# Output weights stored per partition and requested behind the last transform table, first output tiles begun with the attention's half of their channels

## The chip, the cores and the metric

The kernel runs on the 8 cores of one Trainium2 chip, the same program on each with its own data. The metric is the device time in microseconds of the slowest core. A core has TensorE (PE in the profile, its weight loads PEld), VectorE (DVE), ScalarE (ACT), GpSimd (POOL) and SyncE (SP), each with an instruction queue of its own, and 16 DMA engines that all queues share.

## The reference

One encoder layer is applied to two inputs, `x_prompt` (2 x 4096 tokens) and `x_sample` (4 x 2048), with 2048 channels:

```python
h = _rmsnorm(x, rms_gain)
proj = jnp.einsum('bsd,de->bse', h, w_in)
q, k, v, g_a, u_f, g_f = jnp.split(proj, [A, 2 * A, 3 * A, 4 * A, 4 * A + F], axis=-1)
...
attn = _dilated_attention(q, k, v).reshape(B, S, A)
attn = attn * jax.nn.silu(g_a.astype(jnp.float32))
four = _fourier_mix(u_f, w_fourier) * jax.nn.silu(g_f.astype(jnp.float32))
mix = jnp.concatenate([attn, four], axis=-1).astype(x.dtype)
return x + jnp.einsum('bse,ed->bsd', mix, w_out)
```

A and F are 1024: 8 attention heads of 128 channels, and 4 Fourier groups of 256. The Fourier branch takes the real part of a 2-D transform over positions and a group's channels, then a linear map per group. What matters here is the end: the gated outputs of both branches stand side by side in 2048 channels and go through one output projection, `w_out` (2048 x 2048), whose result is added to `x`.

## The kernel before

Each core computes 2048 tokens of output. It goes through four stages, one after the other on TensorE.

1. Projections: tokens by `w_in`, in bf16. The results go to DRAM (keys, values, queries, both gates, and the Fourier branch's rows `US`).
2. Attention, head by head. GpSimd multiplies each head's result with its gate into `mixA` (8 blocks of 128 channels by 2048 tokens); the last block is done some microseconds after TensorE has left this stage.
3. Fourier transforms in four passes, `i` = 0 to 3 (`pe_transform`, line 1030), with tables of cosines and sines that are loaded from `dft`. `TB[0]` serves pass 0 and `TB[1]` pass 1; a third table is loaded into `TB[0]` for passes 2 and 3 once pass 0 has used it (SyncE waits for the eighth transform, `s_T`). Passes 0 and 1 read `urO`, passes 2 and 3 `urE`, each 2 MB in rows of 1 KB. A pass has four groups; ScalarE copies each transform from its bank `pt` to `te` and `to`, the middle channels go through bank `px` (line 1047) and one more small copy into `to`, and two maps per group (`pe_maps`, lines 1061 and 1062) follow, each a step behind its transform. VectorE multiplies each map's result with the gate that lies in `mixF` (line 1464).
4. Output projection: 64 tiles of 128 tokens by 512 columns, column group by column group. A tile is 16 matmuls over the channels, the first 8 from `mixA`, the other 8 from `mixF`, into one of four banks `py` (line 1110), which stand where the transforms' banks `pt` stood. VectorE adds `x` (`xr`) and evicts to `yo` (line 1471), and SyncE stores. Tile n waits for the eviction of tile n - 4.

The weights of a column group are in `wo0` to `wo3`, 2 MB of bf16 each. GpSimd requests them, since the DMA casts f32 to bf16, in two halves per group (`pool_load_wo`). `w_out` lies in DRAM as the reference has it, [2048, 2048], and a half is 256 columns wide, so every piece read is 1 KB long and every piece written 512 bytes. The input weights `w_in` are stored per partition by the host: a load reads 16 KB for each partition without a gap. `wo0` is requested when the attention's last products are under way, `wo1` and `wo2` after the last `mixA` product, `wo3` after pass 1 has ended, since it lies over the second table and `urO`.

The transfers that SyncE requests in this part, in order: the second table, `urE`, `XT`, four tiles of `xr`, the third table. Each queue hands its transfers on in order. GpSimd's queue is q0 in the profile (software_dynamic), SyncE's is q1 (hardware_dynamic).

TensorE's program is written out by hand: transforms and maps as above, then the last map, then a wait for all 32 products into `mixF`, then the 64 output tiles. The names of the waits: `s_Tev` counts copies out of `pt`, `s_mixF` products into `mixF`, `s_mixA` products into `mixA`, `s_yo` evictions of output tiles, `d_TB[0]` landings in `TB[0]` (16 per transfer), `d_wo[g]` those of `wo`.

Of the kernel before, what the change touches and what calls it, by code (L numbers as in the profile page):

```python
# [10 lines left out]
F32 = mybir.dt.float32  # L11
# [5 lines left out]
DM = 2048  # L17
# [270 lines left out]
def build(debug=False):  # L288
    nc = bass.Bass("TRN2", target_bir_lowering=False)

    def D(name, shape, dt, kind="ExternalInput"):
        return nc.dram_tensor(name, shape, dt, kind=kind).ap()
# [7 lines left out]
    qg = D("qg", [128, 1], F32)  # L300
    kg = D("kg", [128, 1], F32)
    w_f = D("w_f", [4, 256, 256], F32)
    w_out = D("w_out", [DM, DM], F32)
    ident_d = D("ident", [128, 128], BF16)
    ones_d = D("ones", [128, 128], BF16)
    onesf_d = D("onesf", [128, 128], F32)
# [14 lines left out]
    with ExitStack() as st:  # L321
        sem = lambda name: st.enter_context(nc.semaphore(name))

        def SB(stack, name, shape, dt):
            return stack.enter_context(nc.sbuf_tensor("sb_" + name, shape, dt))
# [7 lines left out]
        def PSn(stack, name, n, shape, dt):  # L333
            return [PS(stack, "%s%d" % (name, i), shape, dt) for i in range(n)]
# [47 lines left out]
        with ExitStack() as sM:  # L382
            mixA = SB(sM, "mixA", [128, 8, NT], BF16)
# [22 lines left out]
            with ExitStack() as s2:  # L406
                TB = [TB0, SB(s2, "TB1", [128, 16, 512], BF16)]
                urO = SB(s2, "urO", [128, 16, 512], BF16)
                wo1 = SB(s2, "wo1", [128, 16, 512], BF16)
                wo2 = SB(s2, "wo2", [128, 16, 512], BF16)  # L410
                gap(s2, "ot", 5120)
                mixF = SB(s2, "mixF", [128, 8, NT], BF16)
                urE = SB(s2, "urE", [128, 16, 512], BF16)
                wo0 = SB(s2, "wo0", [128, 16, 512], BF16)
# [11 lines left out]
            with ExitStack() as s2:  # L426
                gap(s2, "TB1", 16384)
                wo3 = SB(s2, "wo3", [128, 16, 512], BF16)
                py = PSn(s2, "py", 4, [128, 512], F32)
# [14 lines left out]
        d_TB = [sem("d_TB%d" % i) for i in range(2)]  # L444
# [6 lines left out]
        d_wo = [sem("d_wo%d" % i) for i in range(4)]  # L451
# [45 lines left out]
        s_mixA = sem("s_mixA")  # L497
# [6 lines left out]
        s_Tev = sem("s_Tev")  # L504
# [3 lines left out]
        s_mixF = sem("s_mixF")  # L508
        s_py = sem("s_py")
        s_yo = sem("s_yo")  # L510
# [240 lines left out]
        def pool_program(h):  # L751
            h.wait_ge(d_xq[2], 16)
            pool_load_unit(h, 0)
            h.wait_ge(d_xq[3], 16)
            for u in range(1, 4):
                pool_load_unit(h, u)
            h.memset(zs[:], 0.0)
            for t in (tP, tM):
                m = h.memset(t[:], 0.0)
            m.then_inc(s_zero, 1)  # L760
            for n in range(N_IT + 2):
                for u in LOADS_AT.get(n, []):
                    if u < 6:
                        h.wait_ge(s_acc, n)
                    pool_load_unit(h, u)
                if n == 14:
                    h.dma_start(out=wn[:], in_=w_n.rearrange("p (c e) -> p c e", c=16)).then_inc(d_wn, 16)
                if n == FIRST_QK + 16:
                    h.wait_ge(s_h, 4 * N_XB)
                    h.dma_start(out=wfb[:], in_=w_f.rearrange("g (c p) e -> p g c e", p=128)).then_inc(d_wf, 16)  # L770
                if n >= 2 and ITEMS[n - 2].qk:
                    pool_rotate(h, ITEMS[n - 2])

            for hd in range(8 + 1):
                if hd == 1:
                    h.wait_ge(s_acc, N_IT)
                    h.wait_ge(s_evD, N_EV["dve"])
                    h.wait_ge(s_evA, N_EV["act"])
                    for o in range(NO):
                        h.wait_ge(d_ot[o], 16 * OT_STORES[o])  # L780
                    h.memset(xr0[:], 0.0).then_inc(s_XR, 1)
                if hd == 8:

                    h.wait_ge(s_pv, 8 * N_BLOCKS)
                    h.wait_ge(s_nD, 28)
                    pool_load_wo(h, 0)
                    h.memset(zp[:], 0.0).then_inc(s_zz, 1)
                    h.wait_ge(s_zz, 1)
                    h.wait_ge(s_zev, 17)
                    h.tensor_copy(out=zp[:, :, 0:100:32], in_=zs[:]).then_inc(s_zp, 1)  # L790
                if hd < 8:
                    h.wait_ge(d_hq[hd % 2], 16 * (hd // 2 + 1))
                    if hd == 0:
                        h.wait_ge(s_rot, N_QK)
                    if hd >= 1:
                        h.wait_ge(s_sc, N_BLOCKS * hd)
                    h.tensor_copy(out=q16[:].rearrange("p (r m) -> p r m", r=16),
                                  in_=qT[hd % 2][:].rearrange("p (m r) -> p r m", r=16)).then_inc(s_q16, 1)
                if hd >= 1:
                    h.wait_ge(s_nD, 4 * hd)  # L800
                    h.wait_ge(d_ga, 16 * hd)
                    h.tensor_tensor(out=mixA[:, hd - 1, :], in0=accN[(hd - 1) % 2][:], in1=gaT[:],
                                    op=ALU.mult).then_inc(s_mixA, 1)
            h.wait_ge(s_mixA, 8)
            pool_load_wo(h, 1)
            pool_load_wo(h, 2)
            h.wait_ge(s_T, 16)
            pool_load_wo(h, 3)

        def pool_load_wo(h, g):  # L810
            for hh in range(2):
                c0 = 512 * g + 256 * hh
                h.dma_start(out=(wo0, wo1, wo2, wo3)[g][:, :, 256 * hh:256 * hh + 256],
                            in_=w_out[:, c0:c0 + 256].rearrange("(c p) n -> p c n", p=128)).then_inc(d_wo[g], 16)

# [235 lines left out]
        def pe_maps(h, i, g):  # L1053
            h.wait_ge(s_Tev, 8 * i + 2 * g + 2)
            h.wait_ge(s_TXev, 4 * i + g + 1)
            for half in range(2):
                n = 8 * i + 2 * g + half
                if n >= 3:
                    h.wait_ge(s_mixF, n - 2)
                cols = slice(128 * half, 128 * half + 128)  # L1060
                h.matmul(pm[n % 3][:], lhsT=Gm[:, g, 0, cols], rhs=te[g][:], start=True, stop=False)
                h.matmul(pm[n % 3][:], lhsT=Gm[:, g, 1, cols], rhs=to[g][:], start=False, stop=True).then_inc(s_map, 1)

        def pe_program(h):
            h.wait_ge(d_c, 112)
            pe_proj(h)

            h.wait_ge(d_mk, 16)
            for n in range(8 * N_BLOCKS + 3):
                if n < 8 * N_BLOCKS:  # L1070
                    pe_scores(h, n // N_BLOCKS, n % N_BLOCKS)
                if n == 3:
                    h.wait_ge(s_ln, N_QK)
                    h.wait_ge(s_zev, 17)
                if n >= 3:
                    pe_values(h, (n - 3) // N_BLOCKS, (n - 3) % N_BLOCKS)

            pe_channel_maps(h)
            for i in range(4):
                if i == 0:  # L1080
                    h.wait_ge(d_ur[0], 16)
                if i == 2:
                    h.wait_ge(d_ur[1], 16)
                    h.wait_ge(d_XT, 16)
                    h.wait_ge(d_XR, 16)
                if i < 3:
                    h.wait_ge(d_TB[i % 2], 16 * (i // 2 + 1))
                for g in range(4):
                    pe_transform(h, i, g, 0)
                    pe_transform(h, i, g, 1)  # L1090
                    if g == 0:
                        if i >= 1:
                            pe_maps(h, i - 1, 3)
                        pe_middle_channels(h, i)
                    else:
                        pe_maps(h, i, g - 1)
            pe_maps(h, 3, 3)

            h.wait_ge(s_mixF, 32)
            h.wait_ge(s_Tev, 32)  # L1100
            h.wait_ge(s_mixA, 8)
            for n in range(64):
                g, t = n // 16, n % 16
                wt = (wo0, wo1, wo2, wo3)[g]
                if t == 0:
                    h.wait_ge(d_wo[g], 32)
                if n >= 4:
                    h.wait_ge(s_yo, n - 3)
                for c in range(16):
                    m = h.matmul(py[n % 4][:], lhsT=(mixA if c < 8 else mixF)[:, c % 8, 128 * t:128 * t + 128],  # L1110
                                 rhs=wt[:, c, :], start=c == 0, stop=c == 15)
                    if c == 15:
                        m.then_inc(s_py, 1)

# [356 lines left out]
        with nc.Block(no_gpsimd_drain=True) as block:  # L1473
            block.tensor(pe_program)
            block.scalar(act_program)
            block.vector(dve_program)
            block.gpsimd(pool_program)
            block.sync(sp_program)
# [117 lines left out]
def make_in_maps(x_prompt, x_sample, rms_gain, w_in, q_norm_gain, k_norm_gain, w_fourier, w_out):  # L1596
# [19 lines left out]
        qg=np.ascontiguousarray(q_norm_gain[0].reshape(128)[order].reshape(128, 1)),  # L1616
        kg=np.ascontiguousarray(k_norm_gain[0].reshape(128)[order].reshape(128, 1)),
        w_f=np.ascontiguousarray(w_fourier[0]),
        w_out=np.ascontiguousarray(w_out[0]),
        ident=ident, ones=ones, onesf=np.ones((128, 128), dtype=np.float32),  # L1620
    )
    zeros = np.zeros((NT, DM), dtype=np.float32)
# [2 lines left out]
    for c in range(8):  # L1625
# [16 lines left out]
        m = dict(shared)  # L1642
# [21 lines left out]
```

## Time and profile before

| | |
|---|---|
| median of 3 runs | 1384.86 us (1383.49 to 1385.12) |
| the profiled execution's own time | 1386.36 us |
| its span, slowest core (core 0) | 1384.8 us |
| spans of the other cores | 1372.7 to 1384.3 us |
| TensorE busy, core 0 | 1294.2 us (93% of the span) |
| VectorE, ScalarE, GpSimd busy | 802.2, 547.3, 303.5 us |
| bytes moved by DMA, core 0 | 205.44 MB, mean 148 GB/s |

The time is that of the slowest core, and the rest of the profile is of that core where no other is named. The span runs from a core's first instruction to its last; what lies around it is in the run's own time. The output projection takes about the last 227 us of the span, the transforms some 74 us before it, and the attention the stretch before these. Times are microseconds from the span's start. Matmuls are pipelined: a row's length for one matmul (0.38 us) is longer than the distance to the next one's start. A granted clock of 1.00 in the profile is the higher of TensorE's two levels, 2.4 GHz; 0.5 is the lower, 1.2 GHz.

### The profile page before, as it was taken

To read this page: it belongs to the slowest core of one execution; us is meant where nothing else is said; L and a number is where in the kernel's file an instruction comes from. 1 tells how busy PE (TensorE), PEld (TensorE's weight loads), DVE (VectorE), ACT (ScalarE), POOL (GpSimd) and SP (SyncE) were. 2 spreads that over 40 slices of the span, in tenths; PEclk is the share of its full clock that TensorE was granted. 3 is DMA by queue.
4 is the path that set the end of the run, shared out by engine and by line. 5 is a ranking of instruction groups with operands and counts; after the bars stand their busy time and mean duration, and the time that the engine had idled before them with its cause. 6 is when DMAs were issued, how large, how long until landed. Compare 5 with 4: busy or idle time off the path is not lost.

```text
span 1384.8 us, 22415 instructions; the slowest of 8 cores (1372.7 to 1384.8 us)
## 1 busy us (share of the span) xinstructions
PE 1294.2 (93%) x6838; PEld 629.5 (45%) x6838; DVE 802.2 (58%) x1144; ACT 547.3 (40%) x967; POOL 303.5 (22%) x220
## 2 busy tenths in 40 slices
PE   0789989999999999999999989889999988999998
PEld 0334434444444444444444434366666533444443
DVE  5367679979897322788850388856767434111111
ACT  3344524455453513444431434467878531000000
POOL 1000000000000002677750367724242400000000
PEclk9979999999999999999999999999999999999999
DMA  9956494424243954342345521186558799555454
GB/s 198 259 173 187 160 285 134 162 66 160 62 164 103 214 128 111 73 99 73 77 110 136 143 86 40 37 239 194 170 173 293 174 196 148 154 137 169 148 157 139
DMA packets 129973, 205.44 MB, mean 148 GB/s; under 512 B 9538, under 2 KB 99396, under 8 KB 119108
## 3 DMA queue, kind: packets, MB, share of 16 engines
q1 hardware_dynamic: 108708, 169.92, 39.2%
q0 software_dynamic: 21152, 34.10, 16.2%
q8 instruction: 61, 1.00, 0.3%
q14 instruction: 52, 0.43, 0.1%
HBM read 187.74 MB, written 50.33 MB: 172 GB/s over the span
## 4 chain that ended last, share of the span: by engine, by line
PE 78%; DMA 7%; DVE 6%; issue 3%; SPq 3%; ACT 2%; POOL 1%; DVEq 0%; ACTq 0%; POOLq 0%
PE ps_pacc L851 31%; PE ps_py L1110 16%; PE ps_pacc L847 10%; PE ps_pacc L876 8%; PE ps_pnum L997 3%; PE ps_pden L999 2%; PE ps_psc L962 2%; PE ps_psc L958 2%; DMA sb_TB<-dft 2%; DMA VR<-sb_ot 2%; PE ps_pt L1030 1%; DMA sb_wbf<-w_in 1%; DMA sb_xq<-x_t 1%; PE ps_pss L941 1%; PE ps_pacc L863 1%
## 5 line engine op out<-in xcount | busy, mean ns | idle before, releaser
L851 PE MATMUL ps_pacc<-sb_hTa,sb_wbf 128*128 128x512 bf16 x2048 | 458.3, 382 | 12.4 <-DVE sb_ot L1404 6.8
L851 PEld LDWEIGHTS ps_pacc<-sb_hTa,sb_wbf 128*128 128x128 bf16 x2048 | 201.5, 98 | 258.4 <-issue 20.6
L1471 DVE TENSOR_TENSOR sb_yo<-ps_py,sb_xr 128x512 f32<-128x512 f32 x64 | 44.3, 692 | 180.0 <-PE ps_py L1110 165.3
L1229 ACT ACTIVATE sb_PT<-ps_psc 128x512 bf16<-128x512 f32 x192 | 111.0, 595 | 49.7 <-PE ps_psc L962 49.1
L726 POOL DMA_DIRECT2D sb_wbf<-w_in x24 | 13.2, 554 | 531.3 <-PE ps_pacc L851 379.3
L1110 PE MATMUL ps_py<-sb_wo,sb_mixA 128*128 128x512 bf16 x512 | 122.5, 383 | 2.9 <-DVE sb_mixF L1464 2.9
L1264 DVE TENSOR_TENSOR sb_xacc<-sb_xacc,sb_sqb 128x512 f32<-128x512 f32 x140 | 96.9, 692 | 47.4 <-ACT sb_sqb L1124 35.1
L749 POOL TENSOR_TENSOR sb_ot<-sb_t 64x512 bf16<-64x512 f32 x80 | 101.9, 1274 | 93.5 <-DVE sb_t L1416 93.1
L746 POOL TENSOR_TENSOR sb_t<-sb_ot,sb_cosT 64x512 f32<-64x512 bf16 x80 | 111.5, 1394 | 46.4 <-DVE sb_ot L1404 46.2
L1110 PE MATMUL ps_py<-sb_wo,sb_mixF 128*128 128x512 bf16 x512 | 121.1, 379 | 0.0
L1168 ACT CAST sb_ot<-ps_pacc 128x512 bf16<-128x512 f32 x80 | 46.8, 585 | 162.9 <-PE ps_pacc L847 90.7
L1161 ACT ACTIVATE sb_sq<-ps_pacc 128x512 bf16<-128x512 f32 x80 | 47.8, 597 | 160.2 <-PE ps_pacc L851 160.2
L847 PE MATMUL ps_pacc<-sb_wbf,sb_hTa 128*128 128x512 bf16 x448 | 102.9, 391 | 4.9 <-DVE sb_hTa L1281 4.5
L1124 ACT ACTIVATE sb_sqb<-sb_xq 128x512 f32<-128x512 f32 x160 | 87.7, 619 | 40.3 <-DMA sb_xq<-x_t 38.1
L1416 DVE TENSOR_TENSOR sb_t<-sb_ot,sb_sinT 32x512 f32<-32x512 bf16 x80 | 93.9, 1173 | 1.1
L1415 DVE TENSOR_TENSOR sb_t<-sb_ot,sb_sinT 32x512 f32<-32x512 bf16 x80 | 84.5, 1057 | 2.5
L958 PE MATMUL ps_psc<-sb_mk,sb_ident 128*128 128x512 bf16 x192 | 74.7, 389 | 6.8 <-DVE sb_ot L1404 4.7
L1404 DVE SCALAR_TENSOR_TENSOR sb_ot<-ps_pacc,sb_kg_t,sb_rs 128x512 bf16<-128x512 f32 x48 | 36.0, 751 | 76.9 <-ACT sb_rs L1205 76.9
L1110 PEld LDWEIGHTS ps_py<-sb_wo,sb_mixA 128*128 128x128 bf16 x512 | 50.3, 98 | 64.3 <-issue 4.7
L1110 PEld LDWEIGHTS ps_py<-sb_wo,sb_mixF 128*128 128x128 bf16 x512 | 50.2, 98 | 60.9 <-issue 0.8
L1170 ACT ACTIVATE sb_ot<-ps_pacc 128x512 bf16<-128x512 f32 x64 | 37.5, 595 | 97.4 <-PE ps_pacc L851 86.1
L847 PEld LDWEIGHTS ps_pacc<-sb_wbf,sb_hTa 128*128 128x128 bf16 x448 | 44.5, 100 | 64.7 <-issue 16.1
(128 smaller groups left out, 1771.0 us busy)
## 6 DMA issues: line engine op xcount, KB each, us to landing
sb_xq<-x_t SPq DMA_DIRECT2D x40, 1024.0 KB, 10.6
sb_wbf<-w_in POOLq DMA_DIRECT2D x24, 1024.0 KB, 11.5
sb_xr<-x_own SPq DMA_DIRECT2D x64, 256.0 KB, 3.7
y<-sb_yo SPq DMA_DIRECT2D x64, 256.0 KB, 3.1
VR<-sb_ot SPq DMA_DIRECT2D x64, 128.0 KB, 2.1
sb_xq<-w_u SPq DMA_DIRECT2D x8, 1024.0 KB, 9.3
KS<-sb_ot SPq DMA_DIRECT2D x64, 128.0 KB, 2.3
sb_kT<-KS SPq DMA_DIRECT2D x8, 1024.0 KB, 7.3
```

The source lines that it names most:

```text
L746: h.tensor_tensor(out=t1[p][:], in0=ot[it.ot][0:64, :], in1=cosT[:, tsl], op=ALU.mult).then_inc(s_t1, 1)
L749: h.tensor_tensor(out=ot[it.ot][0:64, :], in0=t1[p][:], in1=t2[p][:], op=ALU.add).then_inc(s_rot, 1)
L847: m = h.matmul(pacc[a][:].rearrange("p (u e) -> p u e", u=2), lhsT=src[:, c, 128 * it.tile:128 * it.tile + 128], rhs=wbf[:, s0:s0 + 2, c, ...
L851: m = h.matmul(pacc[a][:], lhsT=wbf[:, sl, c, 128 * it.sub:128 * it.sub + 128], rhs=src[:, c, :], start=c == 0, stop=c == 15)
L876: m = h.matmul(acc.rearrange("p (u e) -> p u e", u=2), lhsT=lhsT(c), rhs=wbf[:, side:side + 2, c, :], start=c == 0, stop=c == 15)
L958: h.matmul(psc[n % NPS][:], lhsT=ident[:], rhs=mk[:, block["mask"]:block["mask"] + 512], start=True, stop=False)
L1110: m = h.matmul(py[n % 4][:], lhsT=(mixA if c < 8 else mixF)[:, c % 8, 128 * t:128 * t + 128], rhs=wt[:, c, :], start=c == 0, stop=c == 15)
L1124: h.activation(out=sqb[m % NSQ][:], in_=xq[x_slot(n)][:, m % 4, :], func=AF.Square).then_inc(s_xs, 1)
L1229: h.activation(out=PT[n % NP][:], in_=psc[n % NPS][:], func=AF.Exp, scale=ATT_SCALE).then_inc(s_pt, 1)
L1264: h.tensor_tensor(out=xacc[:], in0=xacc[:], in1=sqb[m % NSQ][:], op=ALU.add).then_inc(s_xh, 1)
L1415: h.tensor_tensor(out=t2[it.q % NS][0:32, :], in0=ot[it.ot][32:64, :], in1=sinT[32:64, tsl], op=ALU.mult)
L1416: h.tensor_tensor(out=t2[it.q % NS][32:64, :], in0=ot[it.ot][0:32, :], in1=sinT[0:32, tsl], op=ALU.mult).then_inc(s_t2, 1)
```

## The change

`w_out` is stored by the host as [4, 128, 8192]: for each column group and each partition the 16 channel blocks' 512 columns, one behind the other. A half of a group is now 8 channel blocks (16 KB for each partition), and a load reads them without a gap. GpSimd waits for the third table's landing before it requests `wo1`, `wo2` and, behind them, `wo3`; `wo0` is requested where it was. TensorE takes the attention's halves (channels 0 to 7) of output tiles 0 and 1 ahead of the last map, those of tiles 2 and 3 behind it, then waits for `mixF`, then takes the other halves of the four tiles, and then tiles 4 to 63 as before. The wait for all copies out of `pt` becomes one per bank.

```diff
-    w_out = D("w_out", [DM, DM], F32)
+    w_out = D("w_out", [4, 128, 16 * 512], F32)
...
+            h.wait_ge(d_TB[0], 32)
             h.wait_ge(s_mixA, 8)
             pool_load_wo(h, 1)
             pool_load_wo(h, 2)
...
         def pool_load_wo(h, g):
             for hh in range(2):
-                c0 = 512 * g + 256 * hh
-                h.dma_start(out=(wo0, wo1, wo2, wo3)[g][:, :, 256 * hh:256 * hh + 256],
-                            in_=w_out[:, c0:c0 + 256].rearrange("(c p) n -> p c n", p=128)).then_inc(d_wo[g], 16)
+                h.dma_start(out=(wo0, wo1, wo2, wo3)[g][:, 8 * hh:8 * hh + 8, :],
+                            in_=w_out[g, :, 4096 * hh:4096 * hh + 4096].rearrange("p (c n) -> p c n", c=8)
+                            ).then_inc(d_wo[g], 16)
...
+            h.wait_ge(s_mixA, 8)
+            h.wait_ge(d_wo[0], 32)
+            for n in range(2):
+                pe_out(h, n, range(8))
             pe_maps(h, 3, 3)
-
+            for n in range(2, 4):
+                pe_out(h, n, range(8))
             h.wait_ge(s_mixF, 32)
-            h.wait_ge(s_Tev, 32)
-            h.wait_ge(s_mixA, 8)
-            for n in range(64):
-                g, t = n // 16, n % 16
-                wt = (wo0, wo1, wo2, wo3)[g]
-                if t == 0:
-                    h.wait_ge(d_wo[g], 32)
-                if n >= 4:
-                    h.wait_ge(s_yo, n - 3)
-                for c in range(16):
-                    m = h.matmul(py[n % 4][:], lhsT=(mixA if c < 8 else mixF)[:, c % 8, 128 * t:128 * t + 128],
-                                 rhs=wt[:, c, :], start=c == 0, stop=c == 15)
-                    if c == 15:
-                        m.then_inc(s_py, 1)
+            for n in range(4):
+                pe_out(h, n, range(8, 16))
+            for n in range(4, 64):
+                if n % 16 == 0:
+                    h.wait_ge(d_wo[n // 16], 32)
+                h.wait_ge(s_yo, n - 3)
+                pe_out(h, n, range(16))
+
+        def pe_out(h, n, chunks):
+            g, t = n // 16, n % 16
+            wt = (wo0, wo1, wo2, wo3)[g]
+            if n < 4 and 0 in chunks:
+                h.wait_ge(s_Tev, 29 + n)
+            for c in chunks:
+                m = h.matmul(py[n % 4][:], lhsT=(mixA if c < 8 else mixF)[:, c % 8, 128 * t:128 * t + 128],
+                             rhs=wt[:, c, :], start=c == 0, stop=c == 15)
+                if c == 15:
+                    m.then_inc(s_py, 1)
...
-        w_out=np.ascontiguousarray(w_out[0]),
+        w_out=np.ascontiguousarray(w_out[0].reshape(16, 128, 4, 512).transpose(2, 1, 0, 3)).reshape(4, 128, 8192),
```

## Rows read from the trace of the kernel before

**Rows 1.** the spans and mean granted clocks of the cores

```profile
core 0: 1384.8 us, clock 0.980
...
core 3: 1384.3 us, clock 0.980
```

**Rows 2.** waits of TensorE, 1080 to 1200 us: us, times, longest

```profile
PE ps_pt L1030 <- DMA sb_TB<-dft: 4.3, 1, 4.3
PE ps_py L1110 <- DVE sb_mixF L1464: 2.9, 1, 2.9
PE ps_pm L1061 <- ACT sb_to L1219: 0.9, 1, 0.9
```

**Rows 3.** timeline of TensorE, core 0: start us, us taken, idle before

```profile
1121.56 0.38 PE L1062 MATMUL ps_pm<-sb_to,sb_Gm 128*128 128x512 bf16 x1
1126.24 1.86 PE L1030 MATMUL ps_pt<-sb_TB,sb_urE 128*128 128x512 bf16 x4 [4.30 <-DMA sb_TB<-dft]
...
1153.02 0.38 PE L1062 MATMUL ps_pm<-sb_to,sb_Gm 128*128 128x512 bf16 x1
1154.33 0.38 PE L1061 MATMUL ps_pm<-sb_te,sb_Gm 128*128 128x512 bf16 x1 [0.94 <-ACT sb_to L1219]
...
1158.23 3.42 PE L1110 MATMUL ps_py<-sb_wo,sb_mixA 128*128 128x512 bf16 x8 [2.87 <-DVE sb_mixF L1464]
```

**Rows 4.** two windows of TensorE: us, busy (x), granted clock, DMA share, GB/s

```profile
1126.20:1131.45 5.25, 5.21 (x14) 0.53 1.25 156
...
1158.20:1165.20 7.00, 6.97 (x25) 0.76 1.19 160
```

**Rows 5.** the chain that ended last: its piece in the output projection

```profile
1158.23 222.87 PE ps_py L1110 x1024
```

**Rows 6.** timeline of SyncE's issues, core 0

```profile
1082.57 0.33 SPq L691 DMA_DIRECT2D sb_TB<-dft  x1
...
1083.47 10.91 SPq L694 DMA_DIRECT2D sb_XT<-dft  x1
...
1103.53 0.82 SPq L699 DMA_DIRECT2D sb_TB<-dft  x1
```

**Rows 7.** timeline of GpSimd, core 0: its issues of the output weights

```profile
1083.11 2.38 POOL L813 DMA_DIRECT2D sb_wo<-w_out  x2 [7.73 <-PE ps_pden L999]
...
1095.73 4.64 POOL L813 DMA_DIRECT2D sb_wo<-w_out  x4 [0.54 <-POOL sb_mixA L802]
```

**Rows 8.** the issue of the second table: time from issue to landing

```profile
DMA to landing us min/median/max: 10.4/10.4/10.4
```

**Rows 9.** the issue of the third table: time from issue to landing

```profile
DMA to landing us min/median/max: 22.5/22.5/22.5
```

**Rows 10.** DMA queues, 1084 to 1126 us: packets, MB, share of 16 engines

```profile
q1 hardware_dynamic: 3072, 7.60, 63.0%
q0 software_dynamic: 4313, 2.20, 43.9%
```

**Rows 11.** DMA queues, 24 to 36 us (input weights alone)

```profile
q0 software_dynamic: 278, 2.02, 100.2%
```

**Rows 12.** DMA queues, 1130 to 1158 us (output weights alone)

```profile
q0 software_dynamic: 7965, 4.05, 123.5%
```

**Rows 13.** DMA queues, 1042 to 1048 us (16 KB rows alone)

```profile
q1 hardware_dynamic: 149, 1.85, 103.8%
```

**Rows 14.** DMA queues, 1050 to 1054 us (1 KB rows alone)

```profile
q1 hardware_dynamic: 1422, 1.46, 109.0%
```

**Rows 15.** timeline of TensorE, core 7: the third table's first matmuls

```profile
1121.66 1.02 PE L1030 MATMUL ps_pt<-sb_TB,sb_urE 128*128 128x512 bf16 x4 [2.80 <-DMA sb_TB<-dft]
```

**Rows 16.** timeline of VectorE, core 0: the last four products into mixF

```profile
1153.07 4.69 DVE L1464 TENSOR_TENSOR sb_mixF<-ps_pm,sb_mixF 128x512 bf16<-128x512 f32 x4 [0.36 <-PE ps_pm L1062]
```

**Rows 17.** the profile's page, costliest groups: eviction of an output tile

```profile
L1471 DVE TENSOR_TENSOR sb_yo<-ps_py,sb_xr 128x512 f32<-128x512 f32 x64 | 44.3, 692 | 180.0 <-PE ps_py L1110 165.3
```

**Rows 18.** timeline of TensorE, core 3: the third table's first matmuls

```profile
1126.76 1.87 PE L1030 MATMUL ps_pt<-sb_TB,sb_urE 128*128 128x512 bf16 x4 [5.52 <-DMA sb_TB<-dft]
```

## The prediction

> **What bounds the kernel now.** I read five views, in this order. The spans of the cores come first, because the time is that of the slowest core: core 0 with 1384.8 us, core 3 half a microsecond behind it [rows 1]. Then the waits of TensorE from the start of the Fourier transforms on [rows 2]: the reader is to see that three waits matter between the attention and the output projection, one for a transfer into the table `TB`, one for ScalarE's last copy into `to`, one for VectorE's last product into `mixF`. The timeline of TensorE puts times on them [rows 3], and the windows with the granted clock show what each wait costs afterwards [rows 4]. The chain that ended last says that from the first output matmul on nothing but TensorE sets the end [rows 5]. So a microsecond that TensorE does not lose before 1158 us is a microsecond off the span. Last I read the DMA side: who issued what and when [rows 6, 7], when the tables landed [rows 8, 9], and how many bytes each queue moved in a stretch [rows 10 to 14].
>
> **The pace of a matmul.** The 1024 output matmuls take 222.87 us [rows 5], of which the first 7.0 us ran at a granted clock of 0.76, a loss of 7.0 x 0.24 = 1.68 us [rows 4]. (222.87 - 1.68) / 1024 = 0.216 us each.
>
> **What is removed, term by term, on core 0.**
>
> 1. The wait for the third table. The last matmul of the second table starts at 1121.56 us, so the next could start at 1121.78; it starts at 1126.24 [rows 3]: 4.46 us.
> 2. The clock after it. For the next 5.25 us, busy throughout, the granted clock is 0.53 [rows 4]: 5.25 x 0.47 = 2.47 us. Core 7 waited 2.80 us at the same place and its next four matmuls took 1.02 us, where core 0's took 1.86 [rows 3, 15]: a wait of 2.8 us cost core 7 no clock, one of 4.3 us did.
> 3. The wait ahead of the last map. 1154.33 - (1153.02 + 0.216) = 1.09 us [rows 3]. The new code has 16 matmuls (the attention's halves of output tiles 0 and 1, 3.46 us) in that place, and they need `mixA`, `wo0` and two free banks, nothing that the last map is waiting for.
> 4. The wait ahead of the output. The four map matmuls end at 1154.33 + 4 x 0.216 = 1155.19; the output starts at 1158.23: 3.03 us [rows 3]. The halves of tiles 2 and 3 now stand there, again 3.46 us. But the last map is itself later. In the old clock times it runs from 1153.24 + 3.46 = 1156.70, its first product has its operand two matmuls later, and VectorE needs 4.69 / 4 = 1.17 us for each product [rows 16]; the first two of those four are done by 1155.4, so the last two run from about 1157.3 to 1159.7. TensorE finishes tiles 2 and 3's halves at 1156.70 + 0.86 + 3.46 = 1161.0. The cover has 1.3 us to spare, and the wait is gone. If that cover were missing, term 4 would come back.
> 5. The clock after that wait, 1.68 us as above [rows 4]. TensorE now has no idle stretch there.
>
> Sum: 4.46 + 2.47 + 1.09 + 3.03 + 1.68 = 12.73 us. Terms 3 to 5 (5.80 us) need only program order; terms 1 and 2 (6.93 us) need the third table to land by 1121.78, and that is where I have to choose.
>
> **When the third table lands.** It is issued at 1103.53 and takes 22.5 us [rows 6, 9]. SyncE's queue carries, in order, the second table, `urE`, `XT`, four tiles of `xr` and the third table: 2.10 + 2.10 + 0.26 + 1.05 + 2.10 = 7.61 MB, and between 1084 and 1126 us that queue moved 7.60 MB. In the same stretch GpSimd's queue moved 2.20 MB [rows 10], and `wo0` alone is 2.10 MB. So `wo1` and `wo2`, though asked for at 1095.73 [rows 7], had hardly had a turn when the table landed: holding them back removes about 0.1 MB, not the 4 MB that it seems to. `wo0` is still asked for at the same moment and still goes ahead of the table. What is left to gain is rate.
>
> The rates of the parts alone: 16 KB rows on SyncE's queue 1.85 MB in 6 us, 308 GB/s [rows 13]; 1 KB rows 1.46 MB in 4 us, 365 GB/s [rows 14]; GpSimd's casting queue with the old pieces 4.05 MB in 28 us, 145 GB/s of what it writes [rows 12]; with the layout that the change gives to `w_out` (which `w_in` already has) 2.02 MB in 12 us, 168 GB/s [rows 11]. Added up for the old kernel: two tables 13.6, `urE` 5.8, `XT` and `xr` about 3.9 (between the two rates), queue of GpSimd 2.20 / 0.145 = 15.2; 38.5 us, where 42 were taken. So some 3.5 us went to the mixing of small pieces. For the new kernel the same sum has 2.10 / 0.168 = 12.5 for `wo0`: 35.8 us. The table lands at 1084 + 35.8 = 1119.8 us if nothing is lost to mixing, at 1123.3 if the 3.5 us stay, and at 1125.3 if the layout brings no rate either (14.5 instead of 12.5). I take the middle of the first and the last, 1122.4: a rest of 0.6 us of term 1, and none of term 2, since core 7's longer wait cost no clock.
>
> By the Trainium skill, the page "DMA: Bandwidth & Descriptors", section Specifications, a transfer reaches line rate from pieces of 512 B on; the old pieces (1 KB read, 512 B written) were there already, so by that rule the layout is worth nothing. The rows differ, 168 against 145 GB/s. By the rule `wo0` would take 14.5 us, the table would land 2 us later than I take, and the time would be about 1374.7; by the rows it is 1372.7.
>
> **What the change adds.** No instruction: the same 1024 output matmuls, the same eight loads of `wo`, with the order changed inside the first four tiles. GpSimd's new wait for the third table holds only the loads of `wo1` to `wo3`; behind it nothing else is queued on GpSimd, since the last `mixA` product stands ahead of it. TensorE waits for them at tiles 16, 32 and 48. With the table in at 1126 at the latest and 6.3 MB at 145 GB/s they are in by 1170 us; tile 16 begins at about 1147 + 256 x 0.216 = 1202. Free, with 30 us of cover. `wo0` is wanted earlier, at about 1147 us instead of 1158; in the sum above it is through before the table is, hence by 1126. The second table is in by 1082.57 + 10.4 = 1093 [rows 6, 8] and is needed 88 matmuls before 1121.78, at 1102.8; a stay of all of `wo0` (12.5 us) ahead of its last part would be needed to bring it near that, and the two queues take turns, so nothing. SyncE issues `XT` with 10.91 us of blocking today [rows 6]; if `urE`'s small rows wait longer behind `wo0`'s large ones, this block grows, but the table stands behind the same transfers on the same queue in any case. The first four output tiles end 1.73 us apart instead of 3.46; the eviction of one takes 0.69 us on VectorE [rows 17], and tile 4 waits only for that of tile 0, three halves (5.2 us) earlier. Nothing.
>
> **From core 0 to the time.** 12.73 - 0.6 = 12.1 us. Core 3, half a microsecond faster, waits 5.52 us at the same place [rows 18], so it stands to gain at least as much, and core 0 stays the slowest or beside it. The profiled execution had 1386.36 us with a span of 1384.8, so 1.5 us lie around the span, and it was 1.5 us over the median of the runs, 1384.86; I subtract from the median: 1384.86 - 12.1 = 1372.7 us.
>
> **Rivals.**
>
> The table still lands late (chance 0.25). The bytes ahead of it are the same, and a transfer is done only when the slowest of 16 engines is; if the loss to mixing and the old rate both stay, TensorE waits 2.2 to 4.5 us, with the clock loss at the upper end. For it: the equality of the bytes. Against it: the better row rate, and no second transfer beside the table's own. Time: with 2.2 us of wait 1384.86 - (12.73 - 2.2) = 1374.3; with all of terms 1 and 2 left 1384.86 - 5.80 = 1379.1.
>
> The tail is not covered (0.05). The last two products come after the halves of tiles 2 and 3, or `wo0` is later than 1147, and terms 3 to 5 come back as one wait: 1384.86 - 6.93 + 0.6 = 1378.5. Against it: the 1.3 us of margin.
>
> Slower: the new rows of `wo0` hold the table up (0.03). Each half now reads 16 KB runs at a pitch of 32 KB, where `w_in` reads them without a gap; if that ran slowly, each microsecond more for `wo0` would make the table a microsecond later. It decides once the new wait and its clock loss exceed 12.73: a wait over 10.3 us, landing after 1132.1, which is 9.7 us later than I take, so `wo0` at 22 us or 95 GB/s. At 72 GB/s, half the old rate (29 us), the table lands at 1139, and the time is 1384.86 + 17.1 + 2.5 - 12.7 = 1391.7. Nothing in the rows speaks for it.
>
> No change (0.03): the table as late as before, and the tail's gain lost to a wait somewhere else.
>
> **How the numbers follow.** My forecast has 0.64; its own range is 1370.7 (no rest, less the 1.4 us by which the lowest of the three runs lay under their median) to 1374.3. The range given reaches on over most of the first rival, to 1378.3; outside lie the end of it, the slower case, no change and some of the second, together under 2 in 10. Faster by over 0.2% (about what a measurement of this kernel can tell from no change): 0.64 + 0.25 + 0.05 = 0.94; within it 0.03; slower 0.03.
>
> **What the changed profile would show.** The wait of TensorE for the table on core 0 at most about 1.5 us, and the clock at 1.00 after it; no wait ahead of the last map or of the output; the third table's landing some 17 to 19 us after its issue; GpSimd's queue moving 8 KB packets, 256 for `wo0`, done well before the table; `wo1` issued when the table has landed; the spread of the cores smaller, since the cores that wait longest today are the slowest. Wrong would be: the table at 1125 or later with the clock at half again (first rival), a wait of VectorE's products in front of the second halves (the second), or a wait for `wo0` or for the table far longer than today's (the slower one).

## The result, and the profile after

The changed kernel takes 0.9924 of the time before [0.9912, 0.9936], which on the median before, 1384.86 us, is 1374.3 us (1372.7 to 1376.0): 10.5 us less, where 12.1 were forecast. Its four comparable runs took 1373.92 to 1376.44 us; the median over all seven, 1376.44, counts three in which one die's cores ran at a lower clock. Run again in a later set it took 0.994 [0.9918, 0.9963]. The profiled execution took 1375.18 us.

The spans of the cores (for [rows 1]): us, mean granted clock.

```profile
core 0: 1373.7 us, clock 0.983
...
core 5: 1373.1 us, clock 0.982
...
core 7: 1370.8 us, clock 0.985
```

The waits of TensorE on core 0 from 1080 to 1200 us (for [rows 2]). Of the three, one is left, and it is a third as long.

```profile
PE ps_pt L1032 <- DMA sb_TB<-dft: 1.5, 1, 1.5
```

The timeline of TensorE on core 0 (for [rows 3]; line 1032 was 1030, 1063 and 1064 were 1061 and 1062, 1122 was 1110). The first row is the sixteen small matmuls between the attention and the transforms, which are used below as a starting mark; in the kernel before they began at 1082.33.

```profile
1082.63 1.91 PE L1011 MATMUL ps_pt<-sb_wfb,sb_csm 128*128 128x256 bf16 x16
...
1121.29 0.38 PE L1064 MATMUL ps_pm<-sb_to,sb_Gm 128*128 128x512 bf16 x1
1123.16 1.02 PE L1032 MATMUL ps_pt<-sb_TB,sb_urE 128*128 128x512 bf16 x4 [1.50 <-DMA sb_TB<-dft]
...
1147.77 3.62 PE L1122 MATMUL ps_py<-sb_wo,sb_mixA 128*128 128x512 bf16 x16
1151.22 0.38 PE L1063 MATMUL ps_pm<-sb_te,sb_Gm 128*128 128x512 bf16 x1
...
1155.54 7.07 PE L1122 MATMUL ps_py<-sb_wo,sb_mixF 128*128 128x512 bf16 x32
```

The attention's halves stand where they were meant to, ahead of the last map and behind it, and no row between 1147.77 and 1155.54 has an idle time before it. Two windows of TensorE with the granted clock (for [rows 4]): 1.00 in both, where 0.53 and 0.76 were.

```profile
1123.10:1128.30 5.20, 5.14 (x24) 1.00 0.48 79
1155.50:1162.50 7.00, 7.00 (x34) 1.00 1.00 185
```

SyncE's issues on core 0 (for [rows 6]), the third table's landing (for [rows 9]), and GpSimd's issues (for [rows 7]).

```profile
1083.78 19.95 SPq L694 DMA_DIRECT2D sb_XT<-dft  x1
1103.82 6.00 SPq L715 DMA_DIRECT2D sb_xr<-x_own  x4
1109.92 0.76 SPq L699 DMA_DIRECT2D sb_TB<-dft  x1
```

```profile
DMA to landing us min/median/max: 13.0/13.0/13.0
```

```profile
1083.40 1.12 POOL L814 DMA_DIRECT2D sb_wo<-w_out  x2 [7.73 <-PE ps_pden L1001]
...
1123.47 3.24 POOL L814 DMA_DIRECT2D sb_wo<-w_out  x6 [27.98 <-DMA sb_TB<-dft]
```

The table landed at 1109.92 + 13.0 = 1122.9 us (1122.4 was forecast), but by another way: SyncE sat 19.95 us in the issue of `XT` instead of 10.91 and asked for the table 6.4 us later than before.

**A measure freed of the start.** The cores reach the marked matmuls at times that differ by some 10 us from core to core and run to run, and their spans differ with them. The span less that start is what the part around the change takes, to its end: the path, below. On core 0 it went from 1384.8 - 1082.33 = 302.47 us to 1373.7 - 1082.63 = 291.07.

**The sum against it.** 302.47 less the prediction's five terms, 12.73, is 289.74. One small gain was not in the sum: GpSimd issues `wo0` in 1.12 us instead of 2.38 [rows 7], so that its work on `zp` is done earlier, and a wait of TensorE for it, 0.40 us before (row below), is gone: 289.34. What is left of the wait for the table is 1123.16 - (1121.29 + 0.216) = 1.65 us: 290.99, and 291.07 was measured. In kernels without any of these waits (below) the path is 289.3 us on most cores. So the five terms have the right size; the rest left of term 1 was 1.65 us and not 0.6.

```profile
1088.10 1.90 PE L1047 MATMUL ps_px<-sb_TB,sb_zp 128*100 128x512 bf16 x8 [0.40 <-POOL sb_zp L790]
```

**What nobody had on the list.** By that measure cores 5 and 7 take 1373.1 - 1077.87 = 295.2 and 1370.8 - 1076.87 = 293.9 us, 4.6 to 5.9 us more than 289.3, though one waits for the table not at all and the other 0.6 us. The largest wait of VectorE on core 5 from 1150 us on, first after, then before (us, times, longest):

```profile
DVE sb_yo L1483 <- DMA sb_xr<-x_own: 167.5, 57, 7.0
```

```profile
DVE sb_yo L1471 <- PE ps_py L1110: 174.2, 62, 5.9
```

In the kernel before, eviction waits for TensorE's tile; here, on this core, for the piece of `x`. The chain that ended last on core 5, near its end:

```profile
1348.36 0.70 DVE sb_yo L1483
...
1349.13 0.33 SPq L708
...
1349.55 5.66 DMA sb_xr<-x_own
...
1355.37 0.70 DVE sb_yo L1483
```

It goes round: an eviction, the store of that tile (SyncE, line 708), only then the request for the `xr` two tiles on, 5.66 us to its landing, and the next eviction but one. One turn is 1355.37 - 1348.36 = 7.01 us for two tiles, and TensorE's two tiles take 6.9; once behind, this core never catches up. Its last tile is evicted at 1368.97, after the last matmuls started at 1361.55. TensorE loses nothing by it until the end, so the price is some 5 us at the end of such a core.

### The profile page after: what moved, and what is told of

Its sections match the earlier page's. It is cut to its first block, busy times and chain, and to the rows that moved or that the text cites. A ratio compares the mean times of both kernels' runs of the same rounds, so it can differ in the third digit from the quotient of the medians.

```text
span 1373.7 us, 22419 instructions; the slowest of 8 cores (1365.2 to 1373.7 us)
## 1 busy us (share of the span) xinstructions
PE 1288.9 (94%) x6838; PEld 628.3 (46%) x6838; DVE 800.0 (58%) x1144; ACT 547.2 (40%) x967; POOL 296.9 (22%) x220
## 4 chain that ended last, share of the span: by engine, by line
PE 76%; DMA 8%; DVE 6%; SPq 4%; issue 3%; ACT 2%; POOL 1%; DVEq 0%; ACTq 0%; POOLq 0%
PE ps_pacc L853 31%; PE ps_py L1122 16%; PE ps_pacc L849 9%; PE ps_pacc L878 8%; DMA sb_xq<-x_t 4%; PE ps_pnum L999 3%; PE ps_pden L1001 2%; PE ps_psc L964 2%; PE ps_psc L960 2%; SPq L694 1%; DVE sb_xacc L1276 1%; DMA sb_wbf<-w_in 1%; PE ps_pss L943 1%; DMA sb_xq<-w_u 1%; PE ps_pt L1032 1%
## 5 line engine op out<-in xcount | busy, mean ns | idle before, releaser
L1416 DVE SCALAR_TENSOR_TENSOR sb_ot<-ps_pacc,sb_qg_t,sb_rs 128x512 bf16<-128x512 f32 x32 | 24.0, 750 | 87.2 <-ACT sb_rs L1217 74.8
```

## The experiments

Two theories stood against each other for the table. The first (A): the DMA engines take turns between the two queues packet by packet, so the size of a packet of `wo` decides how long `urE` and what is behind it on SyncE's queue take, and the layout and GpSimd's new wait belong together. The rival (B) is the prediction's: bytes and rates, by which the layout is worth some 2 us and the new wait about 0.1 MB. Each ratio is against the kernel before on the same chip. A path comes from one profiled execution of a kernel, and not all of these were on one chip.

### The layout alone

```diff
-    w_out = D("w_out", [DM, DM], F32)
+    w_out = D("w_out", [4, 128, 16 * 512], F32)
...
-                h.dma_start(out=(wo0, wo1, wo2, wo3)[g][:, :, 256 * hh:256 * hh + 256],
+                h.dma_start(out=(wo0, wo1, wo2, wo3)[g][:, 8 * hh:8 * hh + 8, :],
```

> The layout of w_out alone; wo1 and wo2 are asked for at once, and TensorE's order is the old one. Theory A (the queues take turns packet by packet, so with 8 KB packets on GpSimd's queue the 1 KB rows of urE and with them the third table wait behind all of wo0, wo1 and wo2): the table lands some 20 us later than before, about 1145 us, TensorE waits some 23 us for it, and the time is about 1400 us or more. Theory B (larger pieces only make the queue faster, 168 against 145 GB/s): the table lands 2 to 3 us earlier, time about 1381.

Measured: 1.0263 [1.0238, 1.0288], 36 us slower. TensorE waits for the third table 34.9 to 38.7 us, on every core; theory A had expected some 23 us, so it was right in kind and short in size, and B had expected a gain. The wait on core 0, and SyncE's issues there:

```profile
PE ps_pt L1030 <- DMA sb_TB<-dft: 37.7, 1, 37.7
```

```profile
1084.35 49.54 SPq L694 DMA_DIRECT2D sb_XT<-dft  x1
1133.98 14.48 SPq L715 DMA_DIRECT2D sb_xr<-x_own  x4
1148.57 0.38 SPq L699 DMA_DIRECT2D sb_TB<-dft  x1
```

The queues (packets, MB, share) of core 0: the layout alone, 1100 to 1120 us; the kernel before, 1094 to 1104; the changed kernel, 1094 to 1104.

```profile
q0 software_dynamic: 425, 3.15, 92.0%
q1 hardware_dynamic: 424, 0.43, 9.2%
```

```profile
q1 hardware_dynamic: 1437, 1.47, 59.1%
q0 software_dynamic: 1437, 0.74, 55.6%
```

```profile
q0 software_dynamic: 185, 1.38, 90.2%
q1 hardware_dynamic: 177, 0.16, 8.8%
```

The first number of each pair is the same, or nearly: packet for packet, whatever is in them. Before, a packet of GpSimd's queue wrote 512 bytes, half of what one of `urE` did; after, most of them write 8 KB, and `urE` gets about a tenth of the bytes for as long as `wo` is there to take turns with. With the layout alone that is 6.3 MB of `wo0` to `wo2`, so SyncE sits 49.54 us in `XT`; with GpSimd's wait it is the 2.1 MB of `wo0`, and 19.95 us. Theory A holds. The Trainium skill, page "DMA: Bandwidth & Descriptors", section "Queues, rings and completion order", says that each DMA engine goes round between the queues that have work and changes over at packet boundaries; the equal counts agree with it.

### GpSimd's new wait alone

```diff
+            h.wait_ge(d_TB[0], 32)
             h.wait_ge(s_mixA, 8)
             pool_load_wo(h, 1)
```

> GpSimd's wait for the third table ahead of wo1 and wo2 alone; old layout, old order. Theory A (the wait withholds only about 0.1 MB that moved before the table landed): table at 1124 to 1126 on the slowest core, time 1383 to 1385, no change that can be told. Theory B (it is the wait that frees the table): table at 1122 to 1123, TensorE's wait about 1 us, time about 1379.

The letters in this text are its own: its theory A is the prediction's 0.1 MB, its B a table freed by the wait.

Measured: 0.9984 [0.9972, 0.9995], 0.7 to 3.9 us, near the first and not the 6 us of the second. TensorE waits for the table 0.6 to 3.6 us on five cores, where before five waited 1.8 to 5.5. With the old small pieces the wait is worth little; what 0.1 MB at 145 GB/s would be worth, 0.7 us, is the interval's lower end.

### TensorE's order alone

```diff
+            for n in range(2):
+                pe_out(h, n, range(8))
             pe_maps(h, 3, 3)
-
+            for n in range(2, 4):
+                pe_out(h, n, range(8))
             h.wait_ge(s_mixF, 32)
```

> TensorE's order alone (attention's halves of tiles 0 to 3 around the last map); old layout, no new wait on GpSimd. My prediction's terms 3 to 5: the waits ahead of the last map and of the output and the half clock after them go, 5.8 us, time about 1379.3, while the wait for the third table stays at 4 to 5 us. Rival: the last two products into mixF come too late behind the moved map and the wait only moves, time 1383 or more.

Measured: 0.9948 [0.9935, 0.9962], 7.2 us. The waits ahead of the last map and of the output are gone on all cores, and the waits for the table stay (3.7 to 4.1 us on four cores, 0.8 on a fifth). Three cores with no wait for it have paths of 289.8 to 289.9 us, and 0.3 to 0.4 of that is still the wait for `zp`; the three such cores of the kernel before have 295.7 to 296.7. That is 5.8 to 7.0 us, against 5.80 for terms 3 to 5. Core 1 of both, span and mark, first with the order, then before:

```profile
core 1: 1366.8 us, clock 0.986
```

```profile
1076.95 1.91 PE L1009 MATMUL ps_pt<-sb_wfb,sb_csm 128*128 128x256 bf16 x16
```

```profile
core 1: 1373.9 us, clock 0.982
```

```profile
1078.21 1.91 PE L1009 MATMUL ps_pt<-sb_wfb,sb_csm 128*128 128x256 bf16 x16
```

1366.8 - 1076.95 = 289.85 and 1373.9 - 1078.21 = 295.69.

### The wait and the order, without the layout

The last two edits together.

> The change without its layout: w_out as before, GpSimd's wait and TensorE's order as in the changed kernel. By my prediction's sum the layout is worth 2 us of the table's landing, so the time is about 1377 and the wait for the table 2 to 4 us on the late cores. Rival (the large packets also delay xr, so that they cost what they bring): 1374 to 1376, like the changed kernel, with shorter waits of VectorE for xr.

Measured: 0.9944 [0.9926, 0.9963], about 1377.9 us, near the expected 1377; TensorE waits 1.7 to 3.0 us for the table on four cores. Core 0:

```profile
PE ps_pt L1031 <- DMA sb_TB<-dft: 3.0, 1, 3.0
```

The parts side by side, by the longest path of any core (for the changed kernel without cores 5 and 7, which VectorE held up): 302.6 us before (core 3), 296.2 with the order, 294.2 with the order and the wait, 291.5 with the layout too. In these profiles the order brings 6.4 us, the wait 2.0 and the layout behind the wait 2.7, where the layout without the wait costs 33 (335.89 against 302.47 on core 0). The times tell the order from the kernel before, but not the last three from one another: 0.9948, 0.9944 and 0.9924, with intervals that overlap. For the wait and the layout the table's landing says more, as several kernels share it. Counted from the mark of its core, the latest landing on any core was 43.3 to 44.8 us with small pieces and no wait (the kernel before, without and with `xr` ahead of the store, and the order alone), 42.2 and 42.9 with the wait (alone and with the order), and 39.5 to 40.6 with wait and layout (the changed kernel twice, and with `xr` ahead of the store). So both bring the table forward, the wait by 0.4 to 2.6 us and the layout behind it by 1.6 to 3.4, by the ends of these ranges.

### The first output weights behind the table too

```diff
-                    pool_load_wo(h, 0)
...
             h.wait_ge(d_TB[0], 32)
             h.wait_ge(s_mixA, 8)
+            pool_load_wo(h, 0)
             pool_load_wo(h, 1)
```

> The changed kernel with wo0 requested behind the third table too. Theory A (wo0's bytes ahead of the table are what is left of the wait): the table lands some 12 us earlier than in the changed kernel, about 1111 on the slowest core, no core waits for it, wo0 is in before 1130 and nobody waits for that either; PE-bound cores gain 1.5 us. The time gains that only if no other core takes over: cores on which VectorE waits for xr (5 and 7 in the changed kernel, spans 1371 to 1373) stay where they are, so about 1373.5 to 1375. Rival: wo0 comes too late for the first output halves, a new wait of TensorE, slower than the changed kernel.

Measured: 0.9918 [0.9904, 0.9931]. No core waits for the table. SyncE's issue of `XT` on core 0, and the waits of VectorE on core 2 from 1150 us on:

```profile
1079.50 8.65 SPq L694 DMA_DIRECT2D sb_XT<-dft  x1
```

```profile
DVE sb_yo L1483 <- DMA sb_xr<-x_own: 164.1, 58, 6.7
```

With no large packets to take turns with, `XT`'s block is 8.65 us, and six cores have a path of 289.3 to 289.4. Core 3 takes 291.0, with 15 waits of VectorE for `xr`, and core 2 takes 295.4: the round of VectorE, `xr` and SyncE, on another core than in the first profile.

### `xr` asked for ahead of the store

The request for a tile's `x` goes out as soon as its buffer is free, two tiles earlier than in the changed kernel.

```diff
-            for n in range(64 + 1):
-                if NX <= n < 64:
-                    h.wait_ge(s_yo, n - NX + 1)
-                    sp_load_xr(h, n)
-                if n >= 1:
-                    ...
+            for n in range(64):
+                g, t = n // 16, n % 16
+                h.wait_ge(s_yo, n + 1)
+                if n + NX < 64:
+                    sp_load_xr(h, n + NX)
+                h.dma_start(out=y[128 * t:128 * t + 128, 512 * g:512 * g + 512],
+                            in_=yo[n % NX][:]).then_inc(d_yo[n % NX], 16)
```

> The changed kernel with each xr tile requested right behind the eviction that frees its buffer, ahead of the store, instead of two evictions later. Theory C (in the changed kernel the loop eviction, store, request of xr, landing of xr, eviction but one paces VectorE on some cores at about 7 us per two tiles, more than TensorE's 6.9, and those cores end 4 to 6 us after what TensorE allows): VectorE's waits for xr fall from up to 168 us on a core to under 20 us on every core, each core's span ends 287 to 289 us after its first transform, and the time, set by a core whose TensorE is late, is 1373.5 to 1374.5. Rival: the xr loads are late because the DMA engines are full, whatever the order; the waits stay.

Measured: 0.9916 [0.9896, 0.9936]. VectorE waits for `xr` on no core, and the paths are 289.3 to 291.3, longest where the table is waited for (0.7 to 1.7 us on four cores). No core had slow pieces of `x` in this execution, though (3.2 to 3.5 us from request to landing in the median of each core between 1250 and 1360 us), so it does not show by itself that the earlier request bears them; a profile below does.

> The kernel before with xr requested ahead of the store. Theory C says that this loop did not set the time there (VectorE's waits for xr were 3 to 25 us per core and TensorE ended last on the slowest cores): no change, 1384 to 1386. If xr had cost the kernel before something too, it is faster by 2 us or more.

The same edit on the kernel before: 0.9992 [0.9977, 1.0008], no difference. There the round had room: `xr` landed within 3.4 us of its request, in the median of core 5 between 1250 and 1360 us, against 5.5 after.

### Both edits, and a second way to an early table

> The changed kernel with both: wo0 requested behind the third table, and xr requested ahead of the store. If both theories hold, no core waits for the table and none is paced by xr; every span is 287 to 288 us after the core's first transform, the slowest about 1372, time about 1373, 1 to 2 us under the changed kernel. Rival: a core that starts the transforms latest still sets the time, and nothing is gained over the changed kernel.

Measured: 0.9915 [0.9893, 0.9937]. Neither wait is left on any core. Spans and starting marks of core 0 and core 5:

```profile
core 0: 1364.4 us, clock 0.986
...
core 5: 1375.3 us, clock 0.984
```

```profile
1075.06 1.91 PE L1009 MATMUL ps_pt<-sb_wfb,sb_csm 128*128 128x256 bf16 x16
```

```profile
1085.96 1.91 PE L1009 MATMUL ps_pt<-sb_wfb,sb_csm 128*128 128x256 bf16 x16
```

1364.4 - 1075.06 = 289.3 and 1375.3 - 1085.96 = 289.3: what is left is when the latest core starts. The time shows no gain over the changed kernel, as the rival had it.

The last set ran the changed kernel again, both edits again, and a third kernel that has `xr` ahead of the store and the third table ahead of the four first tiles of `xr`, with `wo0` where it was:

```diff
-            for n in range(NX):
-                sp_load_xr(h, n)
             h.wait_ge(s_T, 8)
             h.dma_start(out=TB[0][:], in_=dft_d[:, 32:48, :]).then_inc(d_TB[0], 16)
+            for n in range(NX):
+                sp_load_xr(h, n)
```

> The changed kernel once more, unaltered, to set the other two of this set against it on one chip. If the time follows from what the traces showed, 1374 to 1376.5 us: TensorE waits for the third table on late cores only (0.8 to 1.8 us), and on one or two cores VectorE waits for xr in more than fifty tiles. If the long waits for xr belonged to one chip or one start, they are gone here, and the next kernel is no faster than this one.

> The changed kernel with both edits: output weights of the first column group asked for behind the third table, and xr asked for as soon as its buffer is free. From the spans measured before, no wait for the table and none for xr on any core; every core's span is its start of the transforms plus 287.5 us. 1371.5 to 1374 us, 0.1 to 0.3% under the changed kernel of the same set. If the rival theory holds, that the waits for xr cost only cores that have room, the two are the same.

> The changed kernel with the third table asked for ahead of the four tiles of xr (1.05 MB less ahead of it) and xr asked for as soon as its buffer is free; the first column group's weights stay ahead. If the rest of the table's wait is a matter of bytes ahead of it on SyncE's queue, 1.05 MB at 308 to 365 GB/s bring the table 2.9 to 3.4 us forward and the wait of 0.8 to 1.8 us is gone on all cores: the same time as with both edits, 1371.5 to 1374 us. If it is a matter of the turns that the two queues take, XT's block still ends at about 1104 us, the table comes no earlier than some 3 us after it, and a wait of 0.5 to 1.5 us stays on late cores.

Measured: the changed kernel 0.994 [0.9918, 0.9963], both edits 0.9921 [0.9902, 0.9941], table ahead of `xr` 0.9916 [0.9903, 0.9929]. These are about 1377.3, 1374.7 and 1374.0 us; the first two lie above what was expected of them. This time the changed kernel's profile has no core with many waits for `xr` (at most 4 times, 12.8 us, core 7) and two with 0.6 us of wait for the table. The other two have neither wait on any core; the paths are 289.3 to 289.4 on all cores with the table ahead of `xr`, and 289.3 to 290.0 with both edits.

The longest of these, on core 3 with both edits, shows what the earlier request is worth. Its span, its mark, and the issues of `xr` between 1250 and 1360 us with the median time to landing:

```profile
core 3: 1369.5 us, clock 0.986
```

```profile
1079.54 1.69 PE L1009 MATMUL ps_pt<-sb_wfb,sb_csm 128*128 128x256 bf16 x14
```

```profile
sb_xr<-x_own SPq DMA_DIRECT2D x30, 256.0 KB, 6.0
```

The pieces of `x` are slower here than on core 2 of the kernel with `wo0` behind the table, 6.0 us against 5.4, and VectorE waits for none of them: the path is 1369.5 - 1079.54 = 290.0 us, where that core, with the old order of the requests, took 295.4.

SyncE's issues of the third kernel on core 0, and the table's landing:

```profile
1083.26 19.94 SPq L694 DMA_DIRECT2D sb_XT<-dft  x1
1103.36 3.83 SPq L697 DMA_DIRECT2D sb_TB<-dft  x1
```

```profile
DMA to landing us min/median/max: 16.6/16.6/16.6
```

It lands at 1119.96, 37.8 us after this core's mark (1082.12), against 1122.92 - 1082.63 = 40.3 in the changed kernel: 2.5 us earlier, a little less than the 2.9 to 3.4 expected of the bytes, and enough. `XT`'s block is as long as in the changed kernel. The intervals of all the versions with the whole change overlap, so by the times none of them is shown to beat it; by the paths an earlier table takes off the 1 to 2 us of wait on late cores, and an earlier `xr` the round of VectorE.

## Why the prediction was right, and where it was not

- Terms 2 to 5, the two waits at the end and both losses of clock, came out as summed. The order alone brought 5.8 to 7.0 us where terms 3 to 5 said 5.80, and with all waits gone the path is 289.3 us against the 289.34 that the sum and the 0.40 for `zp` give. The cover of term 4 held by the margin forecast: VectorE's last two products end at 1151.92 + 2.44 = 1154.36, 1.2 us ahead of the second halves at 1155.54, where 1.3 was said.

```profile
1151.92 2.44 DVE L1476 TENSOR_TENSOR sb_mixF<-ps_pm,sb_mixF 128x512 bf16<-128x512 f32 x2 [1.88 <-PE ps_pm L1064]
```

- Term 1 was mis-sized: 1.65 us of wait were left on core 0, not 0.6, and 0.6 to 1.8 on four more. The table came at 1122.9, half a microsecond after the forecast, and was wanted at 1121.51, 0.27 us sooner than in the sum, as the wait for `zp` had gone. That the forecast came so near is in part luck: no row decided for the middle of two sums, which is 1122.55 and not 1122.4, so that by its own sums the rest was 0.8 us.
- "The third table's landing some 17 to 19 us after its issue" was wrong: 13.0 us, after an issue 6.4 us later. The prediction had said that the block of `XT` might grow and that the table would still stand "behind the same transfers on the same queue", and so it did: the landing came out near the sum of the bytes. What it did not carry on is that the longer block moves the table's issue; it counted the 17 to 19 us from the old one.
- "holding them back removes about 0.1 MB, not the 4 MB that it seems to" was true of the trace before and false of the change. `wo1` and `wo2` had hardly had a turn because their packets, like those of `wo0`, were small and many; the layout makes them few and large, and then the same loads, not held back, cost 36 us. The prediction's "the two queues take turns" had the mechanism; the price of a turn, 8 KB against 1 KB, was not put in.
- That the layout is worth something, and not nothing, held behind the wait: the table's latest landing came 1.6 to 3.4 us earlier with it, and 2.7 us of path went, of which 0.3 to 0.4 is `zp`. The time does not decide it: 1374.3 (1372.7 to 1376.0) lies nearer to the 1374.7 that the prediction has without a gain from the layout than to its 1372.7. Whether the gain is the better rate or less loss to mixing no run here separates.
- The slower rival, `wo0`'s rows holding the table up, was priced by slow rows. They are not slow, 3.15 MB in 20 us or 157 GB/s with the layout alone; the way to a loss was the number of large packets, and the change avoids it by its wait.
- On the output's VectorE the prediction said "Nothing". It looked at the first four tiles only. On cores 5 and 7 of the profiled execution the round through `xr` took 4.6 to 5.9 us. It cost that execution's time nothing, as core 0 ended later (1373.7 against 1373.1), and would cost whenever it meets a late core.
- The time is 1.6 us above the forecast and equals the lower figure of the first rival, 1374.3, which had a wait of 2.2 us. The wait of 1.65 us lies between that and the 0.6 forecast; the full clock after it is the forecast's. Of the 1.6 us, 1.05 are the rest of term 1, less 0.4 for `zp`; what remains is inside the interval of the ratio, and no run here divides it.

Open: why `xr` takes 5.5 us on some cores in some executions. On core 5 the DMA engines were busy 0.79 of the time from 1250 to 1350 us for 152 GB/s, in the kernel before 0.50 for 153 (the last two columns of the rows below, after first; ahead of them stand the busy times of the engines and the clock). The same bytes keep the engines busy longer, and no run here shows what slows them. Medians of 5.4 us and more stand on four cores in all: 5 and 7 here, core 2 with `wo0` behind the table, core 3 with both edits. All four are of kernels with the layout and the wait; with small pieces the longest median of a core is 4.5 us. That is too few to show that the change brings it on: of the changed kernel's own two profiles one has it, the other not.

```profile
1250.00:1350.00 100.00, 100.00 (x465) 45.40 (x464) 20.07 (x29) 0.00 (x0) 0.00 (x0) 1.00 0.79 152
```

```profile
1250.00:1350.00 100.00, 100.00 (x465) 45.30 (x463) 20.05 (x29) 0.00 (x0) 0.00 (x0) 1.00 0.50 153
```

## What to carry to other kernels

Before a transfer is given larger pieces, count the packets of both queues in the stretch that it shares, not only the megabytes: if the counts are equal, the other queue will get bytes in proportion to its own packet's size, and larger pieces here are a delay there unless the load is held back or small. Take a stall's worth from the row where it ends and subtract each core's own start before comparing, because where the cores start at different times the slowest one hides what an edit did. Work that needs only what is long done, put in place of a wait, is worth that wait and the clock after it; then look at the loop that runs with the least slack behind it.

## What the runs showed of the hardware

- Two queues with work got the same number of packets: 1437 and 1437, 424 and 425, 177 and 185.
- SyncE's issue of one small transfer blocked, on core 0, for 8.65, 10.91, 19.95 and 49.54 us, behind the same 2 MB of small rows: in this order with nothing of `w_out` on the other queue, its small pieces, 2 MB of its large pieces, and 6 MB of them.
- The clock after a wait of TensorE: after 2.65 us (core 2 of the kernel with the wait and the order) the next four matmuls took 1.02 us, after 2.96 (core 0 there) 1.87, and after 3.90 (core 3 of the kernel with the order alone) 1.02 again. The granted clock over the 5.2 us that followed was 1.00, 0.74 and 1.00: full 2.4 GHz twice, and in part 1.2 GHz once. The longest of these three waits was not followed by the lower level, and a shorter one was.

```profile
1123.54 1.02 PE L1031 MATMUL ps_pt<-sb_TB,sb_urE 128*128 128x512 bf16 x4 [2.65 <-DMA sb_TB<-dft]
```

```profile
1124.21 1.87 PE L1031 MATMUL ps_pt<-sb_TB,sb_urE 128*128 128x512 bf16 x4 [2.96 <-DMA sb_TB<-dft]
```
